# Splitting of float32 weights for TensorE: the low part in one GpSimd instruction instead of two

### What is the reference?

```python
for l in range(DEPTH):                       # DEPTH = 2
    h = _rmsnorm(x, g_mix[l])
    proj = h @ w_in[l]
    ...
    ys = jnp.stack([y_a, y_b, y_c, y_d], axis=2)
    branch = jnp.einsum('bsnc,ncd->bsnd', ys, w_branch[l])
    mixed = jnp.sum(gates * branch, axis=2)
    x = x + mixed @ w_out[l]
    x = x + _conv_ffn(_rmsnorm(x, g_ffn[l]), w_up[l], ...)
```

### What was edited?

GpSimd's subtraction for one unit was two instructions, one for the columns 0 to 511 and one for 512 to 1023, and the signal `lo_ready` was on the second. It becomes one instruction over all 1024 columns that carries the signal. The waits ahead of it, the data, the ring and the programs of the other engines stay as they are.

```diff
                 pool.wait_ge(unit_done, d.next(unit_done, 1, "slot"))
-                pool.tensor_tensor(w_lo[s][:, 0:D // 2], raw[s][:, 0:D // 2], w_hi[s][:, 0:D // 2].bitcast(F32), ALU.subtract)
-                pool.tensor_tensor(w_lo[s][:, D // 2:D], raw[s][:, D // 2:D], w_hi[s][:, D // 2:D].bitcast(F32), ALU.subtract)\
+                pool.tensor_tensor(w_lo[s][:, :], raw[s][:, :], w_hi[s][:, :].bitcast(F32), ALU.subtract)\
                     .then_inc(lo_ready, d.inc(lo_ready))
```

### What does the profiler show before the change?

How to read it: one execution, slowest core, us unless ns; L and a number is a source line. 1 busy time by engine, 2 the same in 40 slices (tenths; PEclk the granted TensorE clock), 3 DMA queues, 4 the chain that set the end, 5 groups by cost and what they waited for, 6 DMA issues and landing times.

```text
span 1624.5 us, 35865 instructions
## 1 busy us (share of the span) xinstructions
PE 1546.5 (95%) x12224; PEld 1495.1 (92%) x12224; DVE 878.1 (54%) x1428; ACT 831.6 (51%) x1242; POOL 1226.9 (76%) x934
## 2 busy tenths in 40 slices
PE   8998989999998998989999999898999999999997
PEld 7987879999998997879999999898989899999997
DVE  3867668544445787668444459665265453322223
ACT  4435555555554435544655556675545444555543
POOL 5964659699987765658899987787757698688884
PEclk9999999999999999999999999999999999999999
DMA  7533325455554533335455555444534355355552
GB/s 257 178 118 108 131 91 181 133 191 181 181 174 161 164 117 105 130 103 168 155 182 181 181 172 201 153 159 143 177 110 142 119 180 181 130 182 181 181 182 90
DMA packets 70380, 253.98 MB, mean 156 GB/s; under 512 B 7696, under 2 KB 10256, under 8 KB 69776
## 3 DMA queue, kind: packets, MB, share of 16 engines
q1 hardware_dynamic: 69424, 247.81, 45.9%
q10 hardware_dynamic: 864, 4.92, 0.9%
HBM read 251.66 MB, written 1.05 MB: 156 GB/s over the span
## 4 chain that ended last, share of the span: by engine, by line
PE 82%; DVE 9%; issue 5%; ACT 1%; DMA 1%; POOL 1%; DVEq 0%; SPq 0%; ACTq 0%; POOLq 0%
PE psum L707 25%; PE psum L708 24%; PE psum L709 24%; DVE arena L1162 2%; PE psum L789 1%; DVE arena L1246 1%; PE psum L826 1%; POOL w_lo L298 1%; PE psum L803 1%; PE psum L861 1%; DMA raw<-in_units 1%; PE psum L852 1%; PE psum L818 1%; DVE rstd L1154 1%; DVE arena L1558 1%
## 5 line engine op out<-in xcount | busy, mean ns | idle before, releaser
L297 POOL TENSOR_TENSOR w_lo<-raw,w_hi 128x512 fp32r<-128x512 f32 x465 | 613.9, 1320 | 378.5 <-ACT w_hi L322 372.9
L707 PE MATMUL psum<-h_hi,w_hi 128*128 128x256 f32 x2456 | 709.3, 289 | 26.5 <-DVE small L1441 12.3
L708 PE MATMUL psum<-h_hi,w_lo 128*128 128x256 f32 x2456 | 701.8, 286 | 0.0
L709 PE MATMUL psum<-h_lo,w_hi 128*128 128x256 f32 x2456 | 701.5, 286 | 0.0
L298 POOL TENSOR_TENSOR w_lo<-raw,w_hi 128x512 fp32r<-128x512 f32 x465 | 636.5, 1369 | 0.0
L322 ACT ACTIVATE w_hi<-raw 128x1024 fp32r<-128x1024 f32 x465 | 486.1, 1050 | 83.4 <-PE psum L709 81.2
L707 PEld LDWEIGHTS psum<-h_hi,w_hi 128*128 128x128 f32 x2456 | 478.7, 195 | 36.8 <-issue 18.9
L708 PEld LDWEIGHTS psum<-h_hi,w_lo 128*128 128x128 f32 x2456 | 478.7, 195 | 0.5
L709 PEld LDWEIGHTS psum<-h_lo,w_hi 128*128 128x128 f32 x2456 | 478.1, 195 | 0.0
L707 PE MATMUL psum<-f_hi,w_hi 128*128 128x256 f32 x672 | 191.2, 284 | 2.8 <-DVE f_lo L1180 2.8
L708 PE MATMUL psum<-f_hi,w_lo 128*128 128x256 f32 x672 | 190.2, 283 | 0.0
(11 more groups left out here) (252 smaller groups left out, 1921.8 us busy)
## 6 DMA issues: line engine op xcount, KB each, us to landing
raw<-in_units SPq DMA_DIRECT2D x465, 512.0 KB, 3.4
arena<-in_consts ACTq DMA_DIRECT2D x1, 2320.0 KB, 8.8
arena<-in_bias ACTq DMA_DIRECT2D x2, 1024.0 KB, 4.8
arena<-in_consts SPq DMA_DIRECT2D x1, 1657.0 KB, 8.3
x<-in_x SPq DMA_DIRECT2D x4, 256.0 KB, 3.6
out<-arena SPq DMA_DIRECT2D x4, 256.0 KB, 2.2
prm<-in_params ACTq DMA_DIRECT2D x2, 153.5 KB, 4.3
common<-in_common SPq DMA_DIRECT2D x1, 192.0 KB, 2.6
```

The costliest lines, as they stand in the source:

```text
L297: pool.tensor_tensor(w_lo[s][:, 0:D // 2], raw[s][:, 0:D // 2], w_hi[s][:, 0:D // 2].bitcast(F32), ALU.subtract)
L707: pe.matmul(out, hi, r_hi, start=start, stop=False, **kw)
L708: pe.matmul(out, lo, r_hi, start=False, stop=False, **kw)
L709: return pe.matmul(out, hi, r_lo, start=False, stop=stop, **kw)
```

### How fast was the old version?

| | before |
|---|---|
| median of 3 runs | 1625.71 us (1620.34 to 1626.36) |
| profiled execution, its own time | 1626.36 us |
| span in its trace | 1624.5 us |
| mean granted TensorE clock | 0.983 of full speed |
| busy: TensorE, VectorE, ScalarE, GpSimd | 1546.5, 878.1, 831.6, 1226.9 us |

### Did it help?

New time over old: 1.028, so slower.

The changed kernel takes 1668.78 us (median of 4 runs, 1667.42 to 1669.57), the kernel before 1623.74 us beside it (4 runs, 1620.34 to 1626.36). The ratio is 1.028, with a 95% interval of 1.0263 to 1.0295. So the change costs 45 us where 27 were forecast: the direction and the main mechanism came out as forecast, the size did not.

What follows compares the result with a forecast made beforehand. TensorE, busy 95%, was taken to bound the kernel, waiting 46.6 us for VectorE's products. Two layers at 11.9 us, plus 4, minus 0.5 gave 27.3 us on 1626.4, stated as 1653 us, range 1628 to 1676.

Steps and rivals of the forecast that it cites:

- GpSimd's own time: GpSimd's merged instruction: 2.4 us (2.3 to 2.52), its saving hidden by idling except at TensorE's `w_lo` wait, gain 0.5 us.
- Step 1: Norms: three gaps fewer for VectorE's first L1162, felt in TensorE's wait for `h_lo`; 0.4 us per layer (0 to 1.2).
- Step 2: Taps beside projections: VectorE falls 0.96 us behind per unit until TensorE stalls 2.5 us per layer (0 to 4).
- Step 3: Later taps: four gaps fewer cost 0.8 us, the earlier twenty taps 0.6 us; 1.4 us per layer (0 to 3.8).
- Step 4: Attention pieces: L1246 ends later, 2.2 us in piece 1, 0.35 in pieces 2 to 5; 3.6 per layer (0 to 6.3).
- Step 5: Gated sum: rounds of 5.5 or 8.2 us, mean 6.85, instead of 5.85; 4 us per layer (0 to 14).
- Step 6: Second block: products, norm, scans and small steps come later for TensorE; 4 us together (0 to 8).
- The clock: Whole kernel: TensorE, idling more, gets a mean clock of 0.980 instead of 0.983, costing 5 us.
- heavier: Rival: gated sum stays at 8.2 us per round and TensorE is granted less clock; 1678 us, chance 0.15.
- covered after all: Rival: VectorE's lateness falls into existing slots, ring and waits, or GpSimd lets it in early; 1628 us, chance 0.20.
- faster: Rival: less GpSimd work frees VectorE sooner and cuts TensorE's waits; 1621 us or less, chance 0.05.

Runs made afterwards that it cites:

- e1: Kernel before with GpSimd's whole 1024-wide instruction only for units prepared in the attention pieces, halves elsewhere; 1644.31 us, ratio 1.0129.
- e5: Kernel before with four 256-wide GpSimd instructions only for units prepared in the attention pieces, halves elsewhere; 1617.95 us, ratio 0.9949.
- e3: Kernel before with the whole 1024-wide GpSimd instruction everywhere except in the attention pieces and the gated sum; 1635.92 us, ratio 1.0062.
- e7: Changed kernel with the reduction writing the negated maximum itself in the first four pieces, without the small negating instruction; 1662.22 us, ratio 1.0227 to the kernel before.
- e2: Kernel before with the whole 1024-wide GpSimd instruction only for units prepared in the gated sum, halves elsewhere; 1643.64 us, ratio 1.0123.
- e11: Kernel before with eight 128-wide GpSimd instructions only for units prepared in the attention pieces, halves elsewhere; 1610.89 us, ratio 0.9908.
- e12: Kernel before with 128-wide GpSimd instructions in the pieces, 256-wide in norm and projection part, and the negated reduction; 1614.21 us, ratio 0.9922.
- e6: Kernel before with four 256-wide GpSimd instructions in every unit; 1630.24 us, ratio 1.0023.

### Why was the prediction right in its mechanism and short in its size?

- **GpSimd's own time**: right. 2.34 to 2.41 us for 2.4, 1136 us busy for about 1150. The 0.5 us of gain did not come: TensorE's wait for `w_lo` went from 1.3 to 8.4 us, most of it in the gated sums.
- **The mechanism** (a VectorE instruction with two SBUF inputs, or L1246, ends only after GpSimd's current one): right. e1 and e5 lengthened and shortened that instruction in one place and the time followed. The chance of 0.75 for slower was on it. But it is narrower than the prediction's last sign, "the whole is wrong if VectorE instructions end while a GpSimd instruction goes on": 80 of the 88 L1394, with one input in PSUM, do just that (last section).
- **Step 1, norms** (0.4 a layer): +1.0 in the first layer together with step 2; e1, in which nothing changes at the norms, shifts by 2.5 us in the stretch with the next norm. Too small to be told.
- **Step 2, taps beside projections** (2.5 a layer): wrong. TensorE is busy 39.00 of the 39.00 us from 44 to 83 us, and e3 shows nothing there either. VectorE and GpSimd in that stretch:

```profile
54.35 3.02 DVE L1195 SCALAR_TENSOR_TENSOR arena<-arena,prm 128x256 f32<-128x256 f32 x2
57.29 0.41 DVE L1282 COPY arena<-psum 128x256 f32<-128x256 f32 x1
57.62 2.70 DVE L1195 SCALAR_TENSOR_TENSOR arena<-arena,prm 128x256 f32<-128x256 f32 x2
...
66.48 4.89 DVE L1195 SCALAR_TENSOR_TENSOR arena<-arena,prm 128x256 f32<-128x256 f32 x2
...
54.28 2.41 POOL L297 TENSOR_TENSOR w_lo<-raw,w_hi 128x1024 fp32r<-128x1024 f32 x1 [0.47 <-ACT w_hi L321]
57.16 2.48 POOL L297 TENSOR_TENSOR w_lo<-raw,w_hi 128x1024 fp32r<-128x1024 f32 x1 [0.47 <-ACT w_hi L321]
60.04 2.55 POOL L297 TENSOR_TENSOR w_lo<-raw,w_hi 128x1024 fp32r<-128x1024 f32 x1 [0.40 <-ACT w_hi L321]
```

  The step that failed is "the second pushes the next W by 0.16 us and the gap after it holds only one". The push grows by 0.07 us with each unit (2.41, 2.48, 2.55), and both taps kept fitting for five units, down to a gap of 0.26 us; only at 66.48 does one miss its gap. VectorE was at most 3.6 us late, and the slots covered it.
- **Step 3, later taps** (1.4 a layer): +2.0 and at most +3.0; e3 has 2.1 in the first layer. The size is near, but by luck, as the place was wrong. The eight taps take 5.53 us instead of 8.36, and TensorE's wait behind them went down from 11.0 to 10.2 us. What is new is a wait of 1.4 us in each layer for the products ahead of them (L1323). The taps in VectorE's timeline, and TensorE's wait:

```profile
136.47 5.53 DVE L1186 SCALAR_TENSOR_TENSOR arena<-arena,prm 128x256 f32<-128x256 f32 x8
...
PE psum L802 <- DVE arena L1323: 2.8, 2, 1.4
```

- **Step 4, the pieces** (3.6 a layer): the term that was mis-sized most. It measured 10.8 and 7.2. The prediction looked at the four L1246 and let the last of them end after a whole instruction rather than a half. It left out the small instruction between the reduction and the exponentials, which the trace of before shows at 0.79 us (0.76 over the sink) once in each of the five later pieces, and what its lateness sets off: `w_hi` comes later, and GpSimd's two units then begin together with L1245. e7 took that link out and got 4.3 and 3.5 us of the stages back. The rest lies in the second piece (the prediction's piece 1, priced at 2.2 us), whose first pair of L1245 still takes 4.06 us, and before the fifth (priced at 0.35), where the small instructions over the sink wait. The second layer lost less, 7.2 us, because the kernel before already takes 16.4 us there from the fifth piece to the sixth, for 13.9 us in the first layer.
- **Step 5, the gated sum** (4 a layer): the rounds came as drawn up, 8.2 and 5.5 us in turn, with a mean of 6.97 for 6.85. But the six rounds lose 41.8 - 35.4 = 6.5 us and the stage loses 7.4 and 7.1. The discount "the rounds without the sigmoid are shorter" failed: the last two took 7.91 and 6.91. That the lost time is TensorE's in full was shown by e2 alone.
- **Step 6, second block** (4): 5.4, and 6.6 in e3.
- **The clock** (part of the rival "heavier"): TensorE's mean granted clock was 0.972 for 0.983. In the first layer's pieces the view by stretches gives 0.94 for 1.00, and TensorE is busy for 72 of 86 us there, for 67 of 75 before. At the lower level of the clock (1.2 GHz) TensorE starts 331 matmuls, for 193 before; starts in close order are mostly 0.213 us apart there and 0.120 at the upper level (2.4 GHz). An estimate: the starts up to 0.4 us apart, each set against the same matmul at the upper level in other runs, lose 15 us for 10 before, so some 5 of the 45 us belong to the clock, as that rival had it. Its price was wrong all the same: it took 5 us for a fall of 0.003, and the clock fell by 0.011. Its other half, rounds that stay at 8.2 us, did not come.

By terms: steps 4 and 5 were forecast at 15.2 us for both layers and came to 32.5; step 2 was forecast at 5 and came to 0; the others at 7 and came to about 12. The 5 us put on the taps, where nothing was lost, hid part of what the pieces lacked, which is luck. The measured 1669 us lies in the stated range of 1628 to 1676, but above the likeliest 1640 to 1666, and nearer to the heavier case (1678) than to the forecast (1653). The rivals "covered after all" and "faster" are refuted by 1669 us, and e3 shows where the first would have been right: in the feed-forward parts and beside the projections the longer wait costs nothing.

### What carries over to other kernels?

The length of a helper engine's instruction is a price that another engine pays. Look in the timeline for instructions of VectorE that take several times their undisturbed duration and end just behind an instruction of GpSimd; then ask for each of them, the tiny ones too, who waits for it. Merge GpSimd's instructions only where nobody waits for VectorE, and cut them shorter where TensorE does: here quarters in two stages, with the negated reduction, gave 14 us, while one instruction for all cost 45, and quarters everywhere gave nothing. And a late instruction isn't only late: follow what it delays until that comes back to collide with the next one.

### What did the hardware show that was not expected?

**Not every VectorE instruction waits.** In the changed kernel L1205, whose one tensor input is in PSUM, takes 0.48 us beside a GpSimd unit (188.54 to 189.02, the unit from 188.60), and the reciprocal L1242 takes its 0.15 us wholly inside that unit (from 188.94). The conv line L1394, with one of its two tensor inputs in PSUM, has its undisturbed duration over all 88 instructions, 80 of which lie wholly inside a GpSimd instruction, while L1402, with both in SBUF, needs 0.43 us alone and 1.84 in the mean:

```profile
L1402 DVE TENSOR_TENSOR mixf<-pre 128x256 f32<-128x256 f32 x44 | 80.9, 1838 | 9.6 <-ACT pre L465 9.4
...
L1394 DVE SCALAR_TENSOR_TENSOR pre<-psum,prm,pre 128x255 f32<-128x255 f32 x88 | 42.5, 483 | 146.5 <-ACT pre L460 146.5
```

The Trainium skill (SBUF — State Buffer, Who interferes with whom) says that a VectorE instruction with at most one SBUF input, outside the modes that use both ports, doesn't contend with GpSimd. By that rule none of L1394's instructions should wait, and the trace agrees: the longest of the 88 takes 0.49 us.

**A waiting VectorE instruction isn't always let in at the next gap.** When GpSimd's instructions follow one another without a pause, one VectorE instruction can wait through many of them: 11 of 128 columns (5.10 us, at the same place in both layers, in e11 and e12), and 3, 3, 5, 8 and 12 of 256 columns in e6. With 512 and 1024 columns no run shows more than one complete instruction. What decides it is open: the starved instructions were issued at different moments of GpSimd's current one, and no run was made for it. In e11 and e12 it takes back part of what the shorter instructions gain.

**GpSimd's price by width.** Start to start, undisturbed: 0.42 us for 128 columns, 0.70 for 256, 1.26 for 512, and 2.34 to 2.41 us long for 1024. That is about 0.15 us fixed and 0.28 for each 128 columns, so the whole instruction saves 0.15 us of GpSimd's 2.5 for each unit, which is what the change could have given at best.
